# Halved loads, another order of own blocks and shift tiles, and the key norms of the gates in two parts, in a diffusion layer on eight cores

## The edit

The second of the six tiles, which was loaded as two column halves of one buffer, comes in two contiguous halves, in the same memory (`xh1`; the host lays that tile out so). The first square of the context moves ahead of the scaling of the first tile. The order of own blocks and shift tiles was 1, tile, 3, tile, 3, tile, 1, tile, and becomes 3, tile, 2, tile, 2, tile, 1, tile; the last own block makes its broadcast sums in bank 5 instead of bank 7. The first query weights are loaded in two halves of eight chunks, and the first two query steps start with the first half of both. In the gates the reciprocal roots of key tiles 2 to 7 are computed in two parts (2 to 4, then 5 to 7) instead of one, and bias, square, total, norm, rotation and transposition of the key tiles move to other steps.

```diff
     xb = [at(f"xb{i}", [128, 16, 512], BF16, SL[s]) for i, s in enumerate((4, 3, 5))]
+    xh1 = [at(f"xh1_{i}", [128, 16, 256], BF16, SL[3] + 8192 * i) for i in range(2)]
...
             load("xctx", xctx, dr["ctxT"])
-            for i, key in enumerate(("xb1", "xb1b")):
-                P.dma("gpsimd", key, xb[1][:, :, 256 * i:256 * i + 256],
-                      k3(dr["xT"][1], 512)[:, :, 256 * i:256 * i + 256])
+            for i in range(2):
+                load(f"xh{i}", xh1[i], dr["xT"][1][:, 4096 * i:4096 * i + 4096])
             load("xb2", xb[2], dr["xT"][2])
...
-    def kv_raw(x, n, w, t, k, v, r):
+    def kv_raw(x, n, w, t, k, v, r, ahead=False):
...
         def square(blk):
-            P.act(sqx[blk % 2][:], x[:, :, blk * 128:blk * 128 + 128], AF.Square)
-
-        square(0)
+            P.act(sqx[blk % 2][:], x(blk), AF.Square)
+
+        if not ahead:
+            square(0)
         for blk in range(n):
-            kv = kv_mm(x[:, :, blk * 128:blk * 128 + 128], w)
+            kv = kv_mm(x(blk), w)
             if blk + 1 < n:
...
     def kv_other(t):
-        kv_raw(xb[t % 3], 4, wkv2, t, lambda blk: kraw[t][:, :, blk, :], lambda blk: V[:, 2 + t * 4 + blk, :, 0:128],
+        def x(blk):
+            tile, o = (xh1[blk // 2], blk % 2) if t == 1 else (xb[t % 3], blk)
+            return tile[:, :, o * 128:o * 128 + 128]
+
+        kv_raw(x, 4, wkv2, t, lambda blk: kraw[t][:, :, blk, :], lambda blk: V[:, 2 + t * 4 + blk, :, 0:128],
                rsx[t % 2])
...
         xs, sq, rbc = own_half(j), sqx[j % 2], rstd_bc[j % 2][:]
-        kv = kv_mm(ub[j % 2][:], wkv2)
+        kv, b = kv_mm(ub[j % 2][:], wkv2), 6 + j % 2 if j < 7 else 5
         if j < 7:
...
         for kc in range(KC):
-            P.mm(bank(6 + j % 2, 128), ones_bf[:], sq[:, kc, :], kc == 0, kc == KC - 1, kc == KC - 1)
+            P.mm(bank(b, 128), ones_bf[:], sq[:, kc, :], kc == 0, kc == KC - 1, kc == KC - 1)
         kv_scale(rsx[t % 2][:, blk:blk + 1], total, kv, kraw[t][:, :, blk, :], V[:, 2 + t * 4 + blk, :, 0:128])
-        P.act(rbc, bank(6 + j % 2, 128), AF.Ln, scale=1.0 / D, bias=eps_sb[:, 0:1])
+        P.act(rbc, bank(b, 128), AF.Ln, scale=1.0 / D, bias=eps_sb[:, 0:1])
         P.act(rbc, rbc, AF.Exp, scale=-0.5)
...
+    def ctx_block(blk):
+        return xctx[:, :, blk * 128:blk * 128 + 128]
+
     P.act(hH[:], xh, AF.Square)
+    P.act(sqx[0][:], ctx_block(0), AF.Square)
     for blk in range(4):
...
     load("xb0", xb[0], dr["xT"][3])
-    kv_raw(xctx, 2, wkv3, 1, lambda blk: kcx[:, :, blk, :], lambda blk: vcx[blk][:], rsc)
+    kv_raw(ctx_block, 2, wkv3, 1, lambda blk: kcx[:, :, blk, :], lambda blk: vcx[blk][:], rsc, True)
     kv_other(1)
...
     own_square(0)
-    own_block(0)
+    for j in range(3):
+        own_block(j)
     mod_tile(wsm[0], 0, 5)
     load("wsm0", wsm[0], dr["w_mod"][2])
-    for j in range(1, 4):
+    for j in range(3, 5):
         own_block(j)
...
     load("wsm1", wsm[1], dr["w_mod"][3])
-    for j in range(4, 7):
+    for j in range(5, 7):
         own_block(j)
...
     own_block(7)
-    load("wq0", wq[0], dr["w_in"][0])
+    for i in range(2):
+        P.dma("gpsimd", f"wq0{i}", wq[0][:, 8 * i:8 * i + 8, :], k3(dr["w_in"][0], 512)[:, 8 * i:8 * i + 8, :])
     own_mod(0, 0, 12)
...
+    def q_mm(i, a, b):
+        half, blk = i // 8, i % 8
+        for kc in range(a, b):
+            P.mm(bank(i % 4), hT[blk // 4][:, kc, (blk % 4) * 128:(blk % 4) * 128 + 128], wq[half][:, kc, :], kc == 0,
+                 kc == KC - 1, kc == b - 1)
+
     def q_step(i):
-        half, blk = i // 8, i % 8
-        b = (0, 1, 2, 3)[i % 4]
-        h = hT[blk // 4]
-        for kc in range(KC):
-            P.mm(bank(b), h[:, kc, (blk % 4) * 128:(blk % 4) * 128 + 128], wq[half][:, kc, :], kc == 0, kc == KC - 1,
-                 kc == KC - 1)
+        half, blk, b = i // 8, i % 8, i % 4
+        if i == 0:
+            q_mm(0, 0, 8)
+            q_mm(1, 0, 8)
+        q_mm(i, 8 if i < 2 else 0, KC)
         for hd in range(4):
...
             k_rstd(0, 16)
+        if i == 15:
+            k_norm(0)
         if i == 7:
...
         ga_step(i // 2, i % 2)
-        if i < 2:
-            flush(1 - i)
         if i == 0:
-            k_norm(0)
             k_rotate(0)
             tab_load(2)
+            k_bias(2)
         if i == 1:
+            flush(0)
             k_norm(1)
+            k_bias(3)
+            k_square(2, 2)
         if i == 2:
+            k_total(2, 2)
+            k_bias(4)
+            k_square(3, 2)
+        if i == 3:
             k_put(rotk[0], 4, CTX, 7)
+            k_total(3, 2)
+            k_square(4, 2)
+        if i == 4:
+            k_total(4, 2)
             k_rotate(1)
             tab_load(3)
-        if i == 4:
+            k_rstd(16, 40)
+            k_norm(2)
+        if i == 5:
+            k_norm(3)
+            k_rotate(2)
+            tab_load(4)
+            k_bias(5)
+        if i == 6:
             k_put(rotk[1], 4, CTX + 512, 7)
-        if 2 <= i < 8:
-            k_total(i, 2)
-        if i < 6:
-            k_bias(2 + i)
-        if 1 <= i < 7:
-            k_square(1 + i, 2)
+            k_bias(6)
+            k_square(5, 2)
         if i == 7:
-            k_rstd(16, 64)
-            k_norm(2)
-            k_norm(3)
-        if i >= 8 and i < 14:
-            t = i - 6
-            if t > 2:
-                k_put(rotk[(t - 1) % 2], 4, CTX + (t - 1) * 512, 7)
+            k_norm(4)
+            k_total(5, 2)
+            k_bias(7)
+            k_square(6, 2)
+        if i == 8:
+            k_put(rotk[0], 4, CTX + 2 * 512, 7)
+            k_total(6, 2)
+            k_square(7, 2)
+        if i == 9:
+            k_rotate(3)
+            tab_load(5)
+        if i == 10:
+            k_total(7, 2)
+            k_rstd(40, 64)
+            k_norm(5)
+        if i in (11, 13, 14, 15):
+            t = {11: 3, 13: 4, 14: 5, 15: 6}[i]
+            k_put(rotk[t % 2], 4, CTX + t * 512, 7)
+        if i in (11, 12, 13, 15):
+            t = {11: 4, 12: 5, 13: 6, 15: 7}[i]
+            if t in (5, 6):
+                k_norm(t + 1)
             k_rotate(t)
...
                 tab_load(t + 2)
-                k_norm(t + 2)
-        if i == 14:
-            k_put(rotk[0], 4, CTX + 6 * 512, 7)
         if i == 7:
...
+    def halves(a):
+        a[1] = a[1].reshape(128, KC, 2, 256).transpose(0, 2, 1, 3).reshape(128, KC * 512)
+        return a
+
     def bcast(a):
...
         m.update({
-            "xT": tiled(xb[other].T, 512), "xq": tiled(xb[t0:t0 + OWN].T, 256), 
+            "xT": halves(tiled(xb[other].T, 512)), "xq": tiled(xb[t0:t0 + OWN].T, 256), 
             "xown": np.ascontiguousarray(xb[t0:t0 + OWN]), "ctxT": tiled(ctx[b].T, CTX)[0],
```

## What the kernel has to compute

```python
shift, scale, gate = split(silu(c) @ w_mod + b_mod, 3)
h = rms_norm(x, norm_g) * (1 + scale) + shift            # context tokens likewise, with c_ctx
q, k, v, ga, b, cg, hh, gc = split(h @ w_in)             # 8 query heads, 2 key heads, head size 128
q, k = rope(rms_norm(q, q_g)), rope(rms_norm(k, k_g))    # context keys are not rotated
attn = silu(ga) * softmax(q @ [k_ctx, k].T / sqrt(128)) @ [v_ctx, v]
conv = silu(gc) * (b * conv3(cg * hh, conv_w))
y = concat(attn, conv) @ w_out
out = rms_norm(x + gate * y, final_norm_g)               # 2 x 4096 latent tokens of 2048
```

## Baseline

| | before |
|---|---|
| time, median of 3 runs (lowest to highest) | 998.12 us (997.56 to 1000.23) |
| profiled execution: its time | 1003.41 us |
| profiled execution: span of the slowest core | 1001.9 us |
| spans of the eight cores | 985.8 to 1001.9 us |
| TensorE matmul busy (PE) | 887.8 us, 89% |
| VectorE busy (DVE) | 441.4 us, 44% |
| ScalarE busy (ACT) | 534.9 us, 53% |
| DMA engines' share, five stretches of 0 to 225 us | 0.93 to 1.11 |
| chain that ended last | PE 67%, DMA 14%, ACT 7%, DVE 6%, issue 4% |

### Its profile

The page is one execution under the profiler, slowest core; times in us unless marked ns, Lnnn a source line. Parts: engine busy times, 40 slices in busy tenths (PEclk is TensorE's granted clock), DMA queues, the critical chain, the costliest instruction groups (busy, mean ns, idle before and its releaser), DMA issues.

```text
span 1001.9 us, 18204 instructions; the slowest of 8 cores (985.8 to 1001.9 us)
## 1 busy us (share of the span) xinstructions
PE 887.8 (89%) x6897; PEld 494.4 (49%) x7020; DVE 441.4 (44%) x735; ACT 534.9 (53%) x834; POOL 55.1 (6%) x63
## 2 busy tenths in 40 slices
PE   0057899797999979999999999999999999999996
PEld 0023444464454434444444444666666666666652
DVE  0112012267788975775555686462211113222236
ACT  0033666556477582000011013889999878878854
POOL 1100000000000000110111112000000000000002
PEclk9998999889899989999999999899999999999998
DMA  9999999996964266647775551942110602020124
GB/s 150 168 170 153 169 156 323 183 157 107 174 124 103 67 148 136 127 96 125 127 126 99 102 108 30 170 126 64 64 54 23 221 2 84 2 85 22 65 84 168
DMA packets 20629, 116.78 MB, mean 117 GB/s; under 512 B 1856, under 2 KB 5952, under 8 KB 13760
## 3 DMA queue, kind: packets, MB, share of 16 engines
q0 software_dynamic: 10608, 83.89, 46.4%
q1 hardware_dynamic: 9936, 31.73, 9.1%
HBM read 177.48 MB, written 12.58 MB: 190 GB/s over the span
## 4 chain that ended last, share of the span: by engine, by line
PE 67%; DMA 14%; ACT 7%; DVE 6%; issue 4%; POOL 0%; ACTq 0%; another core or an unknown queue 0%; DVEq 0%; SPq 0%; POOLq 0%
PE PS L173 66%; DMA wst<-w_mod 8%; ACT PT L192 4%; DMA wsm<-w_mod 3%; DVE kraw L195 2%; DMA xc<-xown 2%; DMA wq<-w_in 2%; DVE t2k L195 1%; DVE ssk L215 1%; ACT sqx L192 1%; PE PS L176 1%; ACT junkq L192 1%; ACT kraw L192 0%; ACT sqk L192 0%; POOL mixC L195 0%
## 5 line engine op out<-in xcount | busy, mean ns | idle before, releaser
L192 ACT ACTIVATE PT<-PS,smx 128x1024 bf16<-128x1024 f32 x272 | 294.7, 1113 | 52.5 <-PE PS L173 49.7
L173 PE MATMUL PS<-hT,wcv 128*128 128x512 bf16 x998 | 227.2, 378 | 1.0
L173 PEld LDWEIGHTS PS<-V,PT 128*128 128x128 bf16 x2176 | 146.8, 99 | 64.3 <-issue 11.1
L173 PE MATMUL PS<-V,PT 128*128 128x130 bf16 x2176 | 168.9, 222 | 0.7 <-ACT PT L192 0.4
L173 PE MATMUL PS<-qT,KT 128*128 128x512 bf16 x513 | 158.0, 385 | 4.8 <-ACT PT L192 2.2
L173 PEld LDWEIGHTS PS<-hT,wcv 128*128 128x128 bf16 x1024 | 98.4, 97 | 117.6
L173 PE MATMUL PS<-wkv,xb 128*128 128x512 bf16 x371 | 91.2, 402 | 29.7 <-DMA xb<-xT 25.8
L208 DVE SCALAR_TENSOR_TENSOR gacc<-wgt,s_f,gacc 128x256 f32<-128x256 bf16 x120 | 72.4, 603 | 12.6
L173 PEld LDWEIGHTS PS<-qT,KT 128*128 128x128 bf16 x544 | 49.9, 99 | 54.8 <-issue 14.7
L192 ACT ACTIVATE sqx<-xb 128x2048 bf16<-128x2048 bf16 x24 | 44.9, 1900 | 57.4 <-DMA xb<-xT 51.5
L173 PE MATMUL PS<-wo,mixC 128*128 128x512 bf16 x237 | 73.4, 385 | 2.4 <-DVE mixA L195 1.3
(11 more groups left out here) (138 smaller groups left out, 841.9 us busy)
## 6 DMA issues: line engine op xcount, KB each, us to landing
wcv<-w_conv POOLq DMA_DIRECT2D x8, 2048.0 KB, 16.0
xb<-xT POOLq DMA_DIRECT2D x5, 2048.0 KB, 40.1
wst<-w_mod POOLq DMA_DIRECT2D x4, 2048.0 KB, 38.7
x<-xq POOLq DMA_DIRECT2D x4, 2048.0 KB, 30.0
wsm<-w_mod POOLq DMA_DIRECT2D x4, 2048.0 KB, 22.5
wgt<-w_gate POOLq DMA_DIRECT2D x8, 1024.0 KB, 15.6
wo<-w_out POOLq DMA_DIRECT2D x4, 2048.0 KB, 18.0
out<-xo SPq DMA_DIRECT2D x14, 512.0 KB, 2.8
```

The lines of the kernel that those rows point to most:

```text
L173: self.op("tensor", lambda e: e.matmul(out, lhsT, rhs, start=start, stop=stop), [out], [lhsT, rhs], signal)
L192: self.op("scalar", lambda e: e.activation(out=out, in_=in_, func=func, **kw), outs, ins)
```

## Measured

Run time went down by 1.1%.

The changed kernel takes 988.2 us (median of four executions) against 998.75 us before (four, one more than above), a ratio of 0.9886 with a 95% interval of 0.9867 to 0.9905: 11.4 us faster by the ratio. The profiled execution took 988.02 us, with a span of 986.5 us on its slowest core, core 2.

A forecast was written before the change was run, and what follows sets the result against it. TensorE, with gaps, was taken to bound the stretch touched; terms for own blocks, bank, query weights, halves and gates summed to 19.4 us, lowered to about 15 because other cores wait less: 983 us, between 975 and 993.

The forecast's parts named there:

- sum of 19.4 us: Whole kernel: the prediction's terms added, 4.5 + 1.5 + 3 + 1 + 8 + 1.4 us, before lowering to about 15 us.
- other cores wait less for wsm and wq: Own blocks and query weights: with wq queuing closer behind the last shift tile, reason to expect about 15 us, not 19.4.
- 8 us of waits for rotk: Gates: earlier roots of the first keys remove 8 of TensorE's 9.7 us waiting for rotk; VectorE's work stays.
- 1.4 us of slow matmuls: Gates: the slow stretch after the longest wait, 16 matmuls in 5.04 us, 1.4 over 3.62, goes too.
- The way to no gain that the prediction named: First convolution group: later wq and VectorE's backlog return the waits, ending at 998 us; within 0.3% 0.06, slower 0.06.
- its reading of the new order: Gates: two key rotations precede the ninth gate step; part of the reasoning for the 8 us.
- 4.5 us for wsm: Own blocks: wsm is wanted two blocks later, at least twice 3.62 us, so its 4.5 us wait goes.
- 1.5 us for the bank: Last own block: its use of another bank frees the shift matmuls of the 1.5 us wait for rstd_bc.
- The slow stretch behind the shift tile: Own blocks: 15 matmuls took 5.98 us against 3.62 for the next 15; may stay, so none of 2.4 us counted.
- 3 of 4.7 us: First query weights: halves let two blocks start on the first half, saving 3 of the 4.7 us wait for wq.
- 1 of 2.7 us: Second tile's load: same bytes through busy DMA engines, so only 1 of the 2.7 us wait for xb counted.

## Afterwards

### Why the prediction was right, and which steps were off

The kernel became 11.4 us faster (ratio 0.9886); 15 us were forecast, 983 us between 975 and 993, and 988.2 us were measured. The main cause of the gain: TensorE's waits between the own blocks and the gates went. With the new order of own blocks, bank 5 and the halved query weights alone the kernel became 7.4 us faster, with the order of the gates alone 3.8 us. What kept the rest: the gates (the 16 gate steps) became 12.1 us shorter, but the first convolution group gave 6.9 us of it back; with the first gate sum (VectorE's sum of weights of the reference's `gate`, which the program had ahead of that group's products) moved behind them the changed kernel became 6.3 us faster still.

That the time fell within the range is in part luck. The forecast took its sum of 19.4 us down to 15 because other cores wait less for wsm and wq and because wq queues closer behind the last shift tile. Most of them do: before, the median core waited 3.4 us for wsm and 2.4 us for wq, against 4.5 and 4.7 on the slowest. But what was missing from the sum was the convolution's loss and that of the early square, and gains that it did not count (2.7 us more in the gates, some 3 us more of the halves) covered part of both.

- **The gates: 8 us of waits for rotk and 1.4 us of slow matmuls.** Right as far as the gates go, even too small: 75.9 to 63.8 us. The step that failed is that the sum ended there. The way to no gain that the prediction named, a backlog of VectorE that returns the waits in the first convolution group, came true for more than half of the gates' gain, and the sum had no term for it. Nor is its reading of the new order exact: by the code three key tiles are rotated ahead of the ninth gate step, where two were before. The mechanism is narrower than a backlog. The first weights of the gate sum are loaded into memory that the last key tiles hold until they are rotated. The last rotation ended 2.7 us before the convolution began, and now ends 4.7 us after. The load then takes 10.2 us and the gate sum 10.4 us, both ahead of the first products in VectorE's order, so TensorE waited 5.9 us, and the 31 matmuls behind took 9.52 us where the 31 ahead had taken 7.07, at a granted clock of 0.50 at first. The Trainium skill says of this clock (TensorE: Matmul & The Clock Gate, What's actually happening) that it has two states, 1.2 and 2.4 GHz; the trace agrees, with 0.50 behind the wait and 1.00 in a stretch of ten microseconds ahead of it.
- **Own blocks, 4.5 us for wsm and 1.5 us for the bank.** Right for wsm: the wait is gone on every core. The term for the bank (the last block's sums go to another of TensorE's accumulators) was too large: that wait is gone too, but TensorE now waits longer for the last shift tile (2.1 us instead of 1.2 on the slowest core), and the stretch from the last own block to the last shift matmul became only 0.5 us shorter. The slow stretch behind the shift tile was left uncounted because the shift tiles stay; it went too, 15 matmuls taking 3.40 instead of 5.98 us. In the kernel before, 15 matmuls behind the second shift tile, which did not wait, had taken 5.13 us, and they too are back at 3.40; what of this is the wait's and what the new order's, no run separated.
- **Query weights, 3 of 4.7 us.** About right: 2.1 us are still waited for the second half. They now lie within the query steps, which is part of why those grew by 3.4 us while the stage before them fell by 9.6; another part is a wait of 2.5 us for ScalarE's squares of the queries. The terms for own blocks, bank and query weights make 9.0 us; put into the kernel before alone, these parts together brought 7.4; no run had one of them by itself.
- **The contiguous halves, 1 of 2.7 us.** The reason, that as many bytes take as long, failed: the wait was for the third tile, behind the halves in the queue, and it is gone on all cores, with the early square put back too; the cores of the kernel before had waited 1.1 to 4.7 us. The same bytes need fewer packets, 16,933 instead of 20,629 in the whole kernel, and between 30 and 120 us the DMA engines moved 167 to 169 GB/s on the eight cores instead of 163 to 166. That the packets are the reason is argued from these numbers, no run shows it. The Trainium skill gives about 358 GB/s per core as what binds loads from the chip's memory (DMA: Bandwidth & Descriptors, Where 436 GB/s comes from); counted at its source, in float32, the traffic of the two slowest cores (165 and 169 GB/s) is twice as large, 330 to 338 GB/s by that estimate, 6 to 8% below that figure.
- **The early square of the context.** The prediction had no term for it. It puts ScalarE to wait for the context's load ahead of the scaling of the first tile, whose banks TensorE needs. With the square put back the kernel became 5.3 us faster. The gain of the halves, some 5.5 us by adding the runs up and some 4 us by when the own blocks start, and this loss nearly cancel, so the 1 us of the prediction was near the net by chance.

### What to carry to other kernels

When a stage is shortened for one engine, compare the end of the other engine's work in it with the start of the next stage, and follow which loads wait for that work's memory; here the margin went from 2.7 us ahead to 4.7 us behind. An instruction moved ahead in an engine's order is free only if its operands are there: look at what stands behind it. Read which tile a wait is for before pricing a change of its load.

### What the runs showed that was not expected

With the second tile loaded as column halves, in rows of 256 values, the DMA engines of a core moved 162 to 166 GB/s between 30 and 120 us (three kernels, eight cores each), against 165 to 169 GB/s with contiguous halves (three kernels). That is some 2%, yet with the column halves every core waited for the tile behind them (1.1 to 4.9 us), and with the contiguous halves none did. The attention, untouched in all six kernels, took from 373.7 to 379.0 us on different cores of one execution of the kernel with the gates alone, though the granted clock was 1.00 on all eight between 612 and 980 us; this was not followed up.
